# Causal mask of the diagonal blocks: a minimum on VectorE behind the exponentials in place of products on TensorE

**Trace summary.** One profiled execution on the slowest core, in us unless ns is written; L12 is line 12 of the kernel. 1 busy time (PEld: TensorE's weight loads), 2 busy tenths in 40 slices (PEclk: granted clock), 3 DMA queues, 4 the chain that ended last, 5 costly groups with the idle time before them and its releaser, 6 DMA issues.

```text
span 2626.3 us, 66611 instructions; the slowest of 8 cores (2614.2 to 2626.3 us)
## 1 busy us (share of the span) xinstructions
PE 2176.3 (83%) x22232; PEld 1073.8 (41%) x22232; DVE 1292.4 (49%) x2014; ACT 1727.5 (66%) x2081; POOL 528.5 (20%) x536
## 2 busy tenths in 40 slices
PE   4667688899679997799977989888988988888884
PEld 2333344444334443444434444443444444444442
DVE  5463535633764347633466435455453355336424
ACT  1344576677466775677756777767777867777780
POOL 3231213221220122211122111112111112111112
PEclk9778899999899998899989999999999999999996
DMA  8777977887454466334644445445634463453341
GB/s 214 153 178 178 213 162 181 205 169 200 123 147 116 108 191 175 106 116 119 202 112 139 135 140 161 117 117 159 196 97 115 114 185 102 112 163 102 105 136 62
DMA packets 411568, 382.60 MB, mean 146 GB/s; under 512 B 251952, under 2 KB 318896, under 8 KB 405040
## 3 DMA queue, kind: packets, MB, share of 16 engines
q1 hardware_dynamic: 403824, 352.08, 47.5%
q0 software_dynamic: 7424, 26.25, 6.7%
HBM read 336.45 MB, written 83.76 MB: 160 GB/s over the span
## 4 chain that ended last, share of the span: by engine, by line
PE 57%; issue 11%; DVE 11%; ACT 9%; DMA 5%; POOL 4%; SPq 1%; DVEq 1%; ACTq 0%; POOLq 0%
PE ps L1184 33%; PE ps L1257 12%; ACT sb_pt L1446 9%; PE ps L1225 8%; DMA sb_kbuf<-ktd 2%; POOL sb_mvr L1841 2%; POOL sb_mvr L1845 1%; PE ps L1236 1%; DVE sb_fb L1754 1%; DVE sb_stt L1487 1%; DMA vd<-sb_sto 1%; DVE sb_stt L1489 1%; PE ps L1279 1%; DVE sb_fb L1653 1%; DVE sb_row L1623 1%
## 5 line engine op out<-in xcount | busy, mean ns | idle before, releaser
L1446 ACT ACTIVATE sb_pt<-ps,sb_small 128x1024 bf16<-128x1024 f32 (+3 forms) x1604 | 1456.5, 958 | 455.8 <-PE ps L1225 225.2
L1184 PE MATMUL ps<-sb_xTt,sb_wr 128*128 128x512 bf16 x2592 | 674.7, 392 | 46.5 <-DVE sb_sto L1600 9.7
L1257 PE MATMUL ps<-sb_vbuf,sb_pt 128*128 128x65 bf16 x10580 | 482.3, 197 | 68.1 <-DVE sb_maps L1553 52.8
L1257 PEld LDWEIGHTS ps<-sb_vbuf,sb_pt 128*128 128x128 bf16 x10580 | 387.3, 99 | 231.9 <-issue 228.5
L1225 PE MATMUL ps<-sb_QX,sb_kbuf 32*128 32x512 bf16 (+3 forms) x1600 | 289.4, 356 | 109.6 <-ACT sb_pt L1446 88.0
L1225 PE MATMUL ps<-sb_QT,sb_kbuf 32*128 32x512 bf16 (+3 forms) x1608 | 288.8, 353 | 81.3 <-ACT sb_pt L1446 72.7
L1184 PEld LDWEIGHTS ps<-sb_xTt,sb_wr 128*128 128x128 bf16 x2592 | 229.0, 100 | 288.6 <-issue 108.4
L1754 DVE TENSOR_SCALAR sb_fb<-ps,sb_small 128x512 f32<-128x512 f32 x172 | 129.0, 750 | 394.7 <-PE ps L1184 394.6
L1184 PE MATMUL ps<-sb_xT,sb_wr 128*128 128x512 bf16 x768 | 199.4, 396 | 6.8 <-DVE sb_fb L1653 2.6
L1225 PEld LDWEIGHTS ps<-sb_QX,sb_kbuf 32*128 32x128 bf16 x1600 | 81.8, 91 | 282.9 <-issue 281.0
L1184 PE MATMUL ps<-sb_Ot,sb_wbr 128*128 128x512 bf16 x736 | 190.3, 382 | 1.7 <-DVE sb_fb L1762 0.9
(11 more groups left out here) (127 smaller groups left out, 2347.0 us busy)
## 6 DMA issues: line engine op xcount, KB each, us to landing
sb_wr<-wbf_cb SPq DMA_DIRECT2D x412, 256.0 KB, 3.2
sb_kbuf<-ktd SPq DMA_DIRECT2D x218, 128.0 KB, 3.5
sb_vbuf<-vd SPq DMA_DIRECT2D x218, 128.0 KB, 4.3
sb_wbr<-wbf_br SPq DMA_DIRECT2D x64, 384.0 KB, 3.8
sb_row<-x_own SPq DMA_DIRECT2D x32, 512.0 KB, 7.8
sb_row<-x_oth SPq DMA_DIRECT2D x32, 512.0 KB, 5.5
hres<-sb_row SPq DMA_DIRECT2D x32, 512.0 KB, 3.6
sb_wv<-wbf_out SPq DMA_DIRECT2D x16, 1024.0 KB, 7.4
```

The lines of the kernel that those rows point to most:

```text
L1184: ins = e.matmul(bank(k, n), lhsT=pairs[i][0], rhs=pairs[i][1], start=(i == 0), stop=(i == len(pairs) - 1))
L1257: ins = e.matmul(ps[:, a0:a0 + VCOL], lhsT=pt[:, t.kt % 2, c * 512 + qb * 128:c * 512 + (qb + 1) * 128], rhs=vb[:, kv, :], start=(s.first ...
L1446: e.activation(out=pt[:, par, :].rearrange("p (c q) -> p c q", c=2)[:, :, t.lo:t.hi], in_=ps[:, 2 * par * 512:(2 * par + 2) * 512].rearran ...
```

**Old kernel.**

- time, median of 3 runs: 2631.29 us (2630.32 to 2633.82)
- the profiled execution: its own time: 2627.89 us
- the profiled execution: span of the slowest core: 2626.3 us
- spans of the 8 cores: 2614.2 to 2626.3 us
- granted TensorE clock, by core: 0.934 to 0.939
- TensorE busy: 2176.3 us (83%)
- ScalarE busy: 1727.5 us (66%)
- VectorE busy: 1292.4 us (49%)
- GpSimd busy: 528.5 us (20%)
- chain of waits that ended last: TensorE 57%, issue 11%, VectorE 11%, ScalarE 9%, DMA 5%, GpSimd 4%

**Computes.**

```python
def one_block(args):
    q_blk, i = args
    q_pos = i * Q_BLOCK + jnp.arange(Q_BLOCK)
    sc = jnp.einsum('bqhcd,bkhcd->bhcqk', q_blk, k, preferred_element_type=jnp.float32) * scale
    dist = q_pos[:, None] - k_pos[None, :]
    bias = -slopes[:, None, None] * dist.astype(jnp.float32)[None]
    sc = jnp.where((dist >= 0)[None, None, None], sc + bias[None, :, None], -jnp.inf)
    p = jax.nn.softmax(sc, axis=-1)
    a = p[:, :, 0] - lam * p[:, :, 1]
    return jnp.einsum('bhqk,bkhe->bqhe', a.astype(v.dtype), v)
...
# the rest of the layer: input projection (1024 to 7168 columns), pooling branch, memory attention,
# three branch projections with sigmoid gates, an output projection, layer norms
```

**Change tried.** The product of the mask tile and the identity is taken out of the scores of each own tile. The constant tile now holds 3.0e38 where the query is at or after the key and 0 elsewhere. Behind the exponential of such a tile, one VectorE instruction takes the minimum of the bf16 weights of the diagonal block (both maps, 128 partitions x 256 elements, in place in SBUF) with that tile. The value products of the step wait for it too. The planner's costs are changed in the same sense, and so the fixed order of all engines is planned anew: the cost of a step's scores no longer has 0.16 per own tile, and 0.2 is booked on VectorE for each new instruction.

```diff
+POS_BIG = 3.0e38
...
-            "E0": 1.75, "E1": 1.8, "E3": 0.62, "start": 1.6}
+            "E0": 1.75, "E1": 1.8, "E3": 0.62, "tri": 0.2, "start": 1.6}
...
     def step_cost(self, s):
         n = max(t.hi - t.lo for t in s.tiles) / 2400.0
-        sc = 0.1 + n * (2 if s.h < EXACT else 1) + sum({"oth": 0.03, "own": 0.16}[t.st] for t in s.tiles if t.edge)
+        sc = 0.1 + n * (2 if s.h < EXACT else 1) + sum(0.03 for t in s.tiles if t.edge and t.st == "oth")
...
         ready = end + 0.18
+        for t in s.tiles:
+            if t.edge and t.st == "own":
+                ready = self.book("dve", end + 0.18, ("tri", s, t)) + 0.2
...
-                        else:
-                            ins = e.matmul(ps[:, g * 512 + q0:g * 512 + q0 + 128], lhsT=maskb[:, :], rhs=ident[:, :],
-                                           start=False, stop=True)
...
                 e.wait_ge(act, nACT["exp", s.no, s.tiles[-1].kt % 2])
+                for t in s.tiles:
+                    if t.edge and t.st == "own":
+                        e.wait_ge(dve, nDVE["tri", s.no, t.kt])
...
+            elif kind == "tri":
+                _, s, t = item
+                par = t.kt % 2
+                if s.no == 0 or (s.j == 0 and s.h == 1):
+                    e.wait_ge(S["csmall2"], N["csmall2"]["all"])
+                a = PTs[s.no % 2][:, par, :].rearrange("p (c q) -> p c q", c=2)[:, :, t.kt * 128:(t.kt + 1) * 128]
+                e.wait_ge(act, nACT["exp", s.no, par])
+                e.tensor_tensor(out=a, in0=a, in1=maskb[:, :].unsqueeze(1).to_broadcast([128, 2, 128]), op=ALU.min).then_inc(dve, 1)
+                nDVE.mark(("tri", s.no, t.kt))
...
-    mask = np.where(qq > kk, NEG_BIG, 0.0).astype(f)
+    mask = np.where(qq >= kk, POS_BIG, 0.0).astype(f)
```

More of the change, by code:

```diff
@@ L1212, in tensor_program @@
                 free(*[2 * par + c for _, par, c in parts])
-                stage = {t: ["keys"] + ["distance"] * (s.h < EXACT) + ["ahead" if t.st == "oth" else "diagonal"] * t.edge
-                         for t in s.tiles}
-                for what in ("keys", "distance", "ahead", "diagonal"):
+                stage = {t: ["keys"] + ["distance"] * (s.h < EXACT) + ["ahead"] * (t.edge and t.st == "oth") for t in s.tiles}
+                for what in ("keys", "distance", "ahead"):
                     for t, par, c in parts:
@@ L1230, in tensor_program @@
                                            rhs=TQ[rows, t.lo:t.hi], start=False, stop=last, tile_position=(32 * g, 0))
-                        elif what == "ahead":
+                        else:
                             k0 = (EXACT + t.kt) * 128
```

**Estimate beforehand.** The prediction took TensorE to bound the kernel where the change acts, at 83% busy. Its sum was 2631 - 32 (products removed) + 10 (given back for minimums), about 2609 us, with a range of 2583 to 2640 us.

**Outcome.** The kernel now needs 0.77% more time.

The kernel after takes 2649.98 us (median; 2645.38 us at the fastest) against 2634.2 us of the kernel before in the same rounds (2628.78 us at the fastest). The ratio is 1.0077, with a 95% interval of 1.0048 to 1.0106: the change costs about 20 us, where 22 us less had been forecast. (Medians are over all runs, ratios leave out runs with a disturbed die, so the two can differ.)

A forecast was written before the change was run, and what follows sets the result against it.

The forecast's parts named there:

- TensorE is the limit, and the products were worth something: In the attention loop TensorE is busy 83% of the span; removing 512 mask products (52.2 us) really saves 20 to 45 us.
- The price of the minimum: Between exponential and value products, 256 added VectorE instructions of 0.25 us, 64 us of work, give back 5 to 20 us.
- behind a 1.3 us instruction the value products wait: In VectorE's in-order list, value products wait behind a 1.3 us instruction; counted within the 5 to 20 us given back.
- VectorE has over 1300 us idle: Over the whole span VectorE, 49% busy, has over 1300 us idle, against 64 us of added minimums.
- The strongest way to the other side: 256 hand-overs through VectorE's queue cost TensorE 0.3 us each, 77 us against 52 to 60 saved: near 2650 us; slower: 0.20.
- The exponentials can start earlier: On diagonal steps, exponentials start earlier without mask products, which ended 86 ScalarE waits of 80.5 us, mostly for other work.

**Why the prediction was wrong.**

It said that TensorE is the limit, that taking 512 mask products off it saves 20 to 45 us, and that 256 minimums on a half idle VectorE give back 5 to 20 us, for 2609 us in the end. The kernel took 2650 us.

**The main cause: value products wait for the minimum.** With the minimums run on spare tiles that nothing else reads, at the same places and with the same wait for the exponential, but with no value product waiting for them, the kernel took 0.9977 of the time before; with the wait it took 1.0077. The wait alone costs 1.0%, 26 us (the intervals are 0.9967 to 0.9987 and 1.0048 to 1.0106), about as much as the removal of the products brings. In the profiles of one core it is 23.4 us: TensorE stands 10.4 us longer, and its same 21720 products take 13.0 us longer in all.

**TensorE is the limit, and the products were worth something: right.** With the products left out and every engine's order kept, the kernel took 0.9908 of the time before, 24 us less. The prediction had 32 us in its sum, of 20 to 45 us that it thought possible.

**The price of the minimum: wrong, and this step failed.** The 5 to 20 us that it gave back for 256 minimums on VectorE were 36 us (1.0077 against 0.9938 with the minimum left out): 26 us for the wait, 10 us for VectorE's own time. The work of one was sized a little low: the estimate was 0.25 us, the profile has a median of 288 ns and a mean of 323 ns, 77.5 us in all for the 64 us expected. (The Trainium skill, VectorE: DVE Perf Modes, "Side-by-side: where the cycles go", takes two bf16 elements a cycle for a two-source operation and some 158 cycles besides, from which an estimate is (128 + 158) / 0.96 GHz = 298 ns; the trace's median agrees.) What was mis-sized is the wait behind other work in VectorE's list. The prediction did name it, "behind a 1.3 us instruction the value products wait", but took one instruction as the size of it. In the trace a minimum can stand behind whole layer norms of row tiles, each of five VectorE instructions with a stop for GpSimd in it, about 5 us long; behind most of two in a row TensorE stood for 8.93 us. The profile charges 85.6 us to 26 of the 256 hand-overs and no wait of value products to the other 230. (The Trainium skill, PSUM — Partial Sum Buffer, "Engine vs sequencer instructions", has the queues of ScalarE, VectorE and GpSimd as strict first in, first out; the timeline agrees, with the minimum at 1366.17 us for an exponential that ended at 1358.19 us.) With 49 minimums moved ahead of that work the kernel took 1.0026 of the time before, 13 us less than after. The 85.6 us are not a price, though. With the minimum gone, a wait of 25.9 us for a bank to be emptied appears, behind the same layer norms, that had been 3.1 us. Behind the two layer norms of the 8.93 us, a stall of 6.90 us is left when no value product waits for a minimum. And all of TensorE's waits that VectorE ended fall by only some 22 us with the wait, from 247.3 to 225.6 us on one core.

**"VectorE has over 1300 us idle": right, and it says nothing here.** The average hides that the busy time comes in blocks of 5 and 10 us, and that an engine that works through an ordered list cannot let a small urgent instruction past, as the minimum at 1366.17 us shows.

**The term that was left out: the new order.** The planner's costs were part of the diff. The new order costs 0.3% without any masking, 0.34% with the old products in it, 8 or 9 us, with intervals of about that width. It may be no pure loss: with the minimum at the same kind of place, the order of before took 1.0053 of the time before and the new one 1.0026, and TensorE's waits for a minimum were 48.9 us in 55 waits where the plan did not know of it, 24.6 us in 24 where it did. Put together, -24 (products) + 8 (order) + 10 (VectorE's time) + 26 (wait) = +20 us. This must come out, as each term is the difference of two neighbouring kernels between before and after; it is a division of the 20 us, not a check of them.

**The strongest way to the other side had the time, and not the shape.** It gave 2650 us from 0.3 us at each of 256 hand-overs, 77 us in all. In the runs the minimum cost 36 us, and a tenth of the hand-overs make all of the waits for it. Against its 77 us it set 52 to 60 us saved, where the removal alone brought 24 us. That its time agrees is luck.

**"The exponentials can start earlier": true of the removal, lost again in the whole.** Waits of exponentials for scores fell from 450.2 to 435.4 us with the products left out. They were 464.7 us with nothing masked in the new order, 465.9 us with minimums that no value product waits for, and 488.3 us in the kernel after. So 29 us of the rise come with the new order and 22 us with the wait, where a TensorE that stands for value products sends the next scores later.

**What stays open** is how far the 13.0 us of longer products are TensorE's clock. After a stall the granted clock reads 0.50, and the time at that level is a median of 331 us before, about 384 us after and about 350 us without the wait. Some 34 us more at half the clock are at most 17 us of work, an estimate that leaves room for all of the 13.0 us; but no run held the clock and kept the stalls. Nor was the rest of the wait looked into: with the 49 moved, 23 us more than without a minimum remain, of which 10 us are VectorE's own time.

**What to carry to other kernels.**

Before work goes from a full engine to an idle one, look not at its idle share but at what stands in its list at the moment the result is needed: the longest block there, with its stops for other engines, is the wait that a bad hand-over can meet. The profile's total for the new wait is no price either, since the same block may hold the engine up anyway: here 85.6 us were charged, and a run with the same work and no wait for it put the price at 26 us. A step between two halves of a tight loop (exponential, value products) has to be put ahead of such blocks, or the blocks cut into pieces between which it fits. And where a plan fixes the order, price the new order by itself: the old mechanism in the new order is one run.

**What the runs showed of the hardware.**

TensorE's granted clock fell with a single stall: in a stretch where it stood for 8.93 us the profile has 0.50 (1.2 GHz) for 10 us, 0.99 ahead of it and 1.00 (2.4 GHz) behind, and the four 128x512 products that took 1.03 us together at 1355.54 us (about 0.22 us from one to the next) were followed, behind the stall, by six that took 2.71 us (about 0.43 us). So that stall cost TensorE more than its own length, by about 1.3 us (six times 0.21 us) in these products alone. The 256 bf16 minimums took 266 ns at the least, 288 ns in the median and 1240 ns at the most; what stretched the longest of them was not looked into.
